# Mixture of experts: bounded row transfers and a pair ring of eight slots in a two-layer hybrid kernel

**Trace summary.** One profiled execution on the slowest core, in us unless ns is written; L12 is line 12 of the kernel. 1 busy time (PEld: TensorE's weight loads), 2 busy tenths in 40 slices (PEclk: granted clock), 3 DMA queues, 4 the chain that ended last, 5 costly groups with the idle time before them and its releaser, 6 DMA issues.

```text
span 1191.4 us, 25483 instructions
## 1 busy us (share of the span) xinstructions
PE 1158.4 (97%) x11675; PEld 886.9 (74%) x11675; DVE 282.2 (24%) x683; ACT 160.6 (13%) x345; POOL 53.4 (4%) x58
## 2 busy tenths in 40 slices
PE   7999899999999999999999999999999999999995
PEld 6889878888888888874587666667768876676651
DVE  5756544000000266442210110110110111011003
ACT  4416211000000125423000000000000000000001
POOL 0012000100000000000101000010010010000010
PEclk9999799999999999999999999999999999999999
DMA  9700095475100717668999999999999999999994
GB/s 344 292 1 2 3 372 210 145 279 177 54 1 1 301 55 308 281 276 330 399 425 422 427 424 424 424 422 424 425 423 424 424 424 425 424 423 425 424 419 188
DMA packets 65410, 359.48 MB, mean 302 GB/s; under 512 B 5160, under 2 KB 14896, under 8 KB 37392
## 3 DMA queue, kind: packets, MB, share of 16 engines
q1 hardware_dynamic: 61616, 347.26, 71.7%
q0 software_dynamic: 3232, 10.36, 2.2%
q10 hardware_dynamic: 448, 0.17, 0.1%
HBM read 350.94 MB, written 6.83 MB: 300 GB/s over the span
## 4 chain that ended last, share of the span: by engine, by line
PE 93%; DMA 4%; DVE 1%; issue 0%; ACT 0%; DVEq 0%; SPq 0%
PE ps L673 93%; DMA W<-in_moe 4%; DMA W<-in_l_w_in 0%; PE ps L735 0%; DVE W L1782 0%; DVE xn L2192 0%; PE ps L1062 0%; ACT S L1606 0%; DVE W L1808 0%; DVE S L1786 0%; ACT S L1381 0%; PE ps L1100 0%; DVE W L1817 0%; DVE W L1804 0%; DVE xn L2117 0%
## 5 line engine op out<-in xcount | busy, mean ns | idle before, releaser
L673 PE MATMUL ps<-W,S 128*32 128x352 f32 (+4 forms) x6904 | 562.8, 466 | 9.6 <-DMA W<-in_moe 5.8
L673 PEld LDWEIGHTS ps<-W,S 128*32 128x32 f32 (+2 forms) x6904 | 374.3, 111 | 177.1 <-issue 69.3
L673 PE MATMUL ps<-xn,W 128*128 128x256 f32 (+1 forms) x1392 | 307.6, 380 | 0.0
L673 PEld LDWEIGHTS ps<-xn,W 128*128 128x128 f32 (+1 forms) x1392 | 263.0, 190 | 39.9 <-issue 3.3
L2132 DVE TENSOR_TENSOR S<-S,ps 128x352 f32<-128x352 f32 x44 | 22.9, 521 | 532.8 <-ACT S L1548 529.5
L673 PE MATMUL ps<-S,W 128*128 128x256 f32 (+2 forms) x648 | 140.8, 375 | 7.0 <-DMA W<-in_l_w_in 7.0
L673 PE MATMUL ps<-S 128*32 128x352 f32 (+4 forms) x1520 | 133.5, 454 | 2.9 <-DMA S<-in_moe 2.5
L673 PEld LDWEIGHTS ps<-S,W 128*128 128x128 f32 (+2 forms) x648 | 117.4, 192 | 23.5 <-issue 8.0
L673 PEld LDWEIGHTS ps<-S 128*32 128x32 f32 (+1 forms) x1520 | 81.9, 113 | 39.1 <-issue 20.9
L1548 ACT ACTIVATE S<-ps 128x352 f32<-128x352 f32 x44 | 18.7, 462 | 557.4 <-PE ps L673 554.6
L1871 DVE TENSOR_TENSOR S<-S,ps 128x256 f32<-128x256 f32 x20 | 8.4, 421 | 194.6 <-ACT S L1458 194.6
(11 more groups left out here) (296 smaller groups left out, 406.2 us busy)
## 6 DMA issues: line engine op xcount, KB each, us to landing
W<-in_moe SPq DMA_DIRECT2D x116, 1408.0 KB, 27.5
W<-in_moe SPq DMA_DIRECT2D x60, 1024.0 KB, 28.3
S<-in_moe SPq DMA_DIRECT2D x28, 1024.0 KB, 28.7
W<-in_l_ffn_w SPq DMA_DIRECT2D x12, 2048.0 KB, 10.4
S<-in_moe SPq DMA_DIRECT2D x12, 1408.0 KB
W<-in_l_ffn_w SPq DMA_DIRECT2D x6, 1536.0 KB
W<-in_l_w_in SPq DMA_DIRECT2D x4, 2048.0 KB, 20.3
W<-in_l_w_out SPq DMA_DIRECT2D x2, 4096.0 KB, 23.2
```

What stands on the lines that cost most here:

```text
L673: return nc.tensor.matmul(o, l, r, start=start, stop=stop, **kw)
```

**Starting point.**

- time, median of 3 runs: 1195.6 us (1195.18 to 1196.11)
- the profiled execution, its own time: 1193.21 us
- its span: 1191.4 us
- PE busy: 1158.4 us (97%)
- DVE, ACT, POOL busy: 24%, 13%, 4%
- mean granted clock: 0.991
- weight transfers, issue to landing (median): 27.5 us (units), 28.3 us (pairs)

**Task.**

```python
logits = (xt @ w_router).astype(jnp.float32)
top_logit, top_idx = lax.top_k(logits, TOP_K)        # TOP_K = 2, N_EXPERTS = 8
gates = jax.nn.softmax(top_logit, axis=-1)
...
def expert_block(args):
    xb, e = args
    return swiglu(xb, w1[e], w3[e], w2[e])           # (silu(x @ w1) * (x @ w3)) @ w2, D_FF = 2816
...
y_slot = yb.reshape(P, D)[dest] * sorted_g[:, None].astype(xn.dtype)
out = jnp.zeros((T, D), xn.dtype).at[sorted_tok].add(y_slot)
```

**Change tried.** Rows of gathers and scatters whose index lies beyond a bound are not transferred. Empty slots now get such an index (`8 * T`, `16 * T` and `4 * T`-based ones), for the last expert's gather they keep row 0. The spare rows of `y_rows` are gone. The pair ring has eight slots in the first pass: slot 6 lies in `S`, over the one-hot matrices, and is first loaded once the indices have been read from them; slot 7 lies in `x`, the residual, and is first loaded once the residual has been transposed. ScalarE no longer writes a scaled copy of the tokens into `x`; only the further passes need it, and they read it back from `x_rows`. `rs` moves into `W`.

```diff
--- before.py
+++ after.py
@@ -38,7 +38,8 @@
 PAIRED = E * NB
 USLOTS = 10
 OVER_SLOTS = 6
-DSLOTS = 6
+DSLOTS = 8
+OVER_PAIRS = 6
 GATHERS = ((0, 1), (1, 4), (4, 8))
 SMALL = (1, 7)
 SMALL_CAP = 64
@@ -63,7 +64,7 @@
 RANKS, FIRST_KEY, SHORT, CAPS = [PICK + 40 + E * i for i in range(4)]
 ROWS_LAST = PICK + 40 + 4 * E
 NCONST = ROWS_LAST + P
-YROWS = 2 * T + 1 + P // 4 + P // 2
+YROWS = 2 * T + 1
 
 
 def constants():
@@ -90,8 +91,8 @@
     c[:, TOK], c[:, TOK + 1] = p + 1, p + 1 + P
     c[:, QUARTER], c[:, SIDE] = p // 32, p // 64
     c[:, EVEN], c[:, ODD] = (p // 32) % 2 == 0, (p // 32) % 2 == 1
-    c[:, SPARE6] = 2 * (2 * T + 1 + P // 4) + p - p // 64
-    c[:, SPARE7] = 4 * (2 * T + 1) + p - p // 32
+    c[:, SPARE6] = 8 * T
+    c[:, SPARE7] = 16 * T
     c[:, EPS] = 1e-6
     c[:, EPS + 1] = 1e-5 * HD
     s, t = s % L, np.arange(L)[None, :]
@@ -125,13 +126,13 @@
         x = sb("x", [P, KD, T])
         xn = sb("xn", [P, KD, T])
         SN = 12900
-        SLOT9, PAIR4, PAIR5 = 12384, 8288, 10336
+        SLOT9, PAIR4, PAIR5, PAIR6 = 12640, 8544, 10592, 6496
         S = sb("S", [P, SLOT9 + 8 * QN])
         cf = sb("cf", [P, NCONST])
         lm = sb("lm", [P, 2 * L], U8)
         vec = sb("vec", [P, NV])
         misc = sb("misc", [P, 96])
-        rs = sb("rs", [P, T])
+        rs = W[:, RC + RS * D:RC + RS * D + T]
         ps = ctx.enter_context(nc.psum_tensor("ps", [P, 8, 512], F32))
 
         def view(buf, start, pattern, /, **dims):
@@ -269,16 +270,18 @@
         OH = view(S, take(CH * E * SLOTS), "p (c e s) -> p c e s", c=CH, e=E, s=SLOTS)
         xtok = xn[:, :, :].rearrange("p (c k) t -> p c (k t)", c=CH)
         xsc = x[:, :, :].rearrange("p (c k) t -> p c (k t)", c=CH)
+        xback = view(S, SLOT9, "p (c n) -> p c n", c=CH, n=D)
         rowsel = S[:, at - CH * E * SLOTS:at - CH * E * SLOTS + E * SLOTS].rearrange("p (b s) -> p b s", s=32)
         xmv = SG[:, :, :].rearrange("p (c e) t -> p c (e t)", c=CH)
         landed, turned = SG[:, 0:3, :].rearrange("p e t -> p (e t)"), SG[:, 3:6, :].rearrange("p e t -> p (e t)")
         UN = 2 * 4 * QN
-        assert at <= PAIR4
+        assert at <= PAIR6 + 2 * D <= PAIR4
         slots = [W[:, UN * i:UN * (i + 1)] for i in range(9)] + [S[:, SLOT9:SLOT9 + UN]]
         w13 = [slot.rearrange("p (w q n) -> p w q n", w=2, q=4, n=QN) for slot in slots]
         xg_over = view(W, UN * OVER_SLOTS, "p (e k s) -> p e k s", e=E, k=KD, s=SLOTS)
         at1 = UN * 9
-        w2t = [W[:, at1 + 2 * D * i:at1 + 2 * D * (i + 1)] for i in range(4)] + [S[:, at:at + 2 * D] for at in (PAIR4, PAIR5)]
+        w2t = [W[:, at1 + 2 * D * i:at1 + 2 * D * (i + 1)] for i in range(4)] + [S[:, at:at + 2 * D] for at in (PAIR4, PAIR5, PAIR6)]
+        w2t += [x[:, :, :].rearrange("p k t -> p (k t)")]
         at1 += 2 * D * 4
         ye = W[:, at1:at1 + D]
         rt = W[:, at1 + D:at1 + D + 128].rearrange("p (n e) -> p n e", n=16)
@@ -312,7 +315,7 @@
 
 
         in_x, in_con, in_late = sem("in_x"), sem("in_con"), sem("in_late")
-        in_d = [sem(f"in_d{i}") for i in range(7)]
+        in_d = [sem(f"in_d{i}") for i in range(7)] + [in_x]
         in_win = in_d[0:7]
         in_wo0 = sem("in_wo0")
         in_u = [sem(f"in_u{i}") for i in range(9)] + [in_late]
@@ -322,6 +325,7 @@
         stored = sem("stored")
         in_x2, in_win2, in_small0 = in_xm, in_z, in_wo1
         in_m, IM0 = in_con, 32
+        in_xr, XR0 = in_xm, 32
 
         dve_seq, act_seq, pool_seq = sem("dve_seq"), sem("act_seq"), sem("pool_seq")
 
@@ -387,6 +391,16 @@
                 before += len([v for v in range(UNITS) if unit_slot(m, v) == s])
             return 16 * (before + u // (OVER_SLOTS if n else USLOTS) + 1)
 
+        def pair_slot(n, v):
+            return v % (OVER_PAIRS if n else DSLOTS)
+
+        def pair_in(n, v):
+            s = pair_slot(n, v)
+            before = D_BASE
+            for m in range(n):
+                before += len([i for i in range(PAIRED) if pair_slot(m, i) == s])
+            return 16 * (before + v // (OVER_PAIRS if n else DSLOTS) + 1)
+
         def adds(n, e):
             return 0 if n == 0 else ADDS + (2 * E + 2) * (n - 1) + 2 * e
 
@@ -519,7 +533,7 @@
             def load_d(n, v):
                 p, i = divmod(v, NB)
                 src = chosen_rows(u2, p, i, NB) if p else u2[v]
-                sp.dma_start(w2t[(PAIRED * n + v) % DSLOTS], src).then_inc(in_d[(PAIRED * n + v) % DSLOTS], 16)
+                sp.dma_start(w2t[pair_slot(n, v)], src).then_inc(in_d[pair_slot(n, v)], 16)
 
             def refill_unit(n, u):
                 ahead = OVER_SLOTS if n else USLOTS
@@ -532,14 +546,18 @@
                     refill_unit(n, g * KD + k)
 
             def refill_down(n, pair):
-                if pair + DSLOTS < PAIRED:
+                ahead = OVER_PAIRS if n else DSLOTS
+                if pair + ahead < PAIRED:
                     sp.wait_ge(m_d, PAIRED * n + pair + 1)
-                    load_d(n, pair + DSLOTS)
+                    load_d(n, pair + ahead)
 
             def first_refills():
                 for g in range(STAGES):
                     for k in range(KD):
                         refill_unit(0, g * KD + k)
+                        if g * KD + k == KD - 1:
+                            sp.wait_ge(ix_done, IX0 + 1)
+                            load_d(0, 6)
                         if g * KD + k == LAST:
                             sp.wait_ge(m_u, LAST + 1)
                             sp.dma_start(wrow, A["wf"].broadcast_to([P, D])).then_inc(in_wf, 16)
@@ -579,6 +597,9 @@
             sp.wait_ge(wo_done, 8)
             load_d(0, 1)
             load_d(0, 2)
+            sp.wait_ge(tk_done, 4)
+            sp.wait_ge(mean_done, 4)
+            load_d(0, 7)
             sp.wait_ge(flag_done, 1)
             over = sp.value_load(flag[0:1, 0:1], min_val=0, max_val=1)
             read_experts()
@@ -591,8 +612,13 @@
                     for i in range(OVER_SLOTS):
                         load_u(n, i)
                     sp.wait_ge(m_d, NB * E * n)
-                    for v in range(DSLOTS):
+                    for v in range(OVER_PAIRS):
                         load_d(n, v)
+                    if n == 1:
+                        sp.wait_ge(m_add, adds(1, 0))
+                        sp.wait_ge(pool_io, 16 * 11)
+                        for c in range(CH):
+                            sp.dma_start(xback[:, c, :], x_rows[1 + P * c:1 + P * (c + 1), :]).then_inc(in_xr, 16)
                     refills(n)
                 sp.wait_ge(m_u, UNITS * PASSES)
                 sp.dma_start(wrow, A["wf"].broadcast_to([P, D])).then_inc(in_wf, 16)
@@ -644,7 +670,8 @@
                     pool.wait_ge(xg_done, XG0 + e - 1)
                 for b in tiles(0, 2 * e):
                     nc.gpsimd.indirect_dma_start(landed[:, T * b:T * (b + 1)], None, x_rows.rearrange("r (i n) -> (r i) n", i=4),
-                                                 bass.IndirectOffsetOnAxis(ap=gidx[:, 3 * e + b:3 * e + b + 1], axis=0)).then_inc(g_in, 16)
+                                                 bass.IndirectOffsetOnAxis(ap=gidx[:, 3 * e + b:3 * e + b + 1], axis=0),
+                                                 bounds_check=4 * (T + 1) - 1, oob_is_err=False).then_inc(g_in, 16)
 
             pool.wait_ge(xs_done, XS0 + CH)
             for c in range(CH):
@@ -656,10 +683,10 @@
             for e in range(E - 1):
                 pool.wait_ge(m_yout, e + 1)
                 nc.gpsimd.indirect_dma_start(y_rows.rearrange("r (h n) -> (r h) n", h=2), bass.IndirectOffsetOnAxis(ap=sidx[:, 0, e:e + 1], axis=0),
-                                             ye[:, 0:512], None).then_inc(y_sent, 16)
+                                             ye[:, 0:512], None, bounds_check=2 * YROWS - 1, oob_is_err=False).then_inc(y_sent, 16)
                 if e not in SMALL:
                     nc.gpsimd.indirect_dma_start(y_rows.rearrange("r (h n) -> (r h) n", h=4), bass.IndirectOffsetOnAxis(ap=sidx[:, 1, e:e + 1], axis=0),
-                                                 ye[:, 512:768], None).then_inc(y_sent, 16)
+                                                 ye[:, 512:768], None, bounds_check=4 * YROWS - 1, oob_is_err=False).then_inc(y_sent, 16)
                 if e + 3 < E:
                     gather(e + 3)
             pool.wait_ge(y_sent, sents(E - 1))
@@ -1133,7 +1160,7 @@
                 e0, e1 = GATHERS[i]
                 pe.wait_ge(oh_done, 2 * n + (1 if i == 0 else 2))
                 if n:
-                    pe.wait_ge(xs_done, XS0 + CH)
+                    pe.wait_ge(xs_done, XS0 + 2 * CH)
                 o, w = (e1 - e0) * SLOTS, KD * n * len(GATHERS)
                 for k in range(KD):
                     if i == 0:
@@ -1185,7 +1212,7 @@
                         pe.wait_ge(m_yout, E)
                     for i in range(2):
                         h = half(i)
```

(21 more changed lines are left out.)

**Predicted.** Two limits side by side: TensorE almost without pause, transfers at 424 GB/s. Transfers end up to 10 us earlier (6.7 ring, 3.5 rows); TensorE gains at most its 8.3 us of waits, 7.5 taken: 1188.1 us, range 1185.3 to 1192.8.

**Effect.** Run time stayed within half a per cent, down by 0.19%.

| | median | runs | ratio to before (95%) | profiled span |
|---|---|---|---|---|
| before, same chips | 1195.59 us | 8 | | 1191.4 us |
| changed | 1192.54 us | 8 | 0.9981 (0.9972 to 0.9990) | 1191.5 us |

The change is worth 0.19%, about 2.3 us by the ratio (3.05 by the two medians), and not 7.5. The two profiled executions have nearly the same span: the one of the kernel before, at 1193.21 us, is 2.4 us under its median. Single executions of either kernel differ by 4 to 5 us, so the size of the gain is read from the ratio and the traces are used for where things happen.

The account below looks back on a forecast made before the run.

Parts of the forecast that it names:

- the rows: Software queue: empty slots left out by the bounds, estimated at 1.4 MB, so 3.5 us of transfer time.
- the ring: Pair loads at the end: two more 1 MB slots, last loads issued two pairs earlier, up to 6.7 us of transfer time.
- at the end it gives up to 6.7 us of transfer time: Last transfers: 5.2 MB took 18.9 us, would take 12.2 at 424 GB/s if issued two pairs earlier.
- the added wait for the indices has no cost: DMA queue early on: the wait holds back refills of a few units, but the backlog covers it; no cost expected.
- the backlog of some 27 us: Weight queue at the wait for the indices: queued transfers of some 27 us were to cover the held-back refills.
- My way to slower: Wait for the indices: backlog runs dry, some 5 us lost, about 1199 us; chance of slower by over 0.2%: 0.03.
- TensorE's 8.3 us of waits: TensorE's waits for expert weights, put in the last 40 us: 8.3 us as the most to gain, 7.5 taken.

**Why the prediction was wrong.**

The forecast was a gain of 7.5 us, to 1188.1 us; 2.3 us (by the ratio) came. The measured 1192.54 us still lies inside the stated range (to 1192.8), but by the width of the range: of the two terms that the forecast rests on, the rows had their size and the ring gave next to nothing. (Below, a unit is a weight transfer of 1408 KB and a pair one of 1024 KB.)

**The main cause.** From 600 us to about 1160 us the kernel is bound by the volume that the DMA engines move at 424 GB/s, and behind that by engines that lag; the ring of eight pairs takes nothing from that volume and does not help those that lag. With the ring alone the kernel took 1194.58 us against 1194.87 before (ratio 0.9995, 0.9985 to 1.0005); with the bounds on the rows and without the ring 1191.59 us against 1194.66 (ratio 0.9971, 0.9960 to 0.9982). The whole change, 1192.54 us against 1195.59 (0.9981, 0.9972 to 0.9990), is the gain of the bounds and, within the error, no more. Even with the new wait moved to a later place and two pairs moved back behind the last unit, the kernel with the ring was only 1.3 us better by the ratios than that without it (0.9960, 0.9946 to 0.9973; the intervals overlap).

**The step that failed.** The term "at the end it gives up to 6.7 us of transfer time" measured 0.6 us (-0.6 to 1.8, from the ratio of the ring alone, with the cost of its new wait in it). I had read the last 20 us before, where the DMA engines moved 360, 350, 218 and 105 GB/s, as starvation: the last pair was issued only at 1164.82 us, so with two more slots the 5.2 MB would pass at 424 GB/s and up to 6.7 us be won. The late issue was there, but it did not set the end. With the new wait and the load behind it four units later in the queue and two pairs moved behind the last unit, the last issue was done by 1149.02 us, 16 us earlier, and from 1160 us the share still fell over 0.79, 0.55 and 0.35 to 0.02: for 7 us it stood at 0.52, some eight of sixteen engines. The last pairs came 2.43 to 2.45 us apart, and 3.68 where the 512 KB for the final norm stand between them. One engine's part of a pair takes 2.47 us at a sixteenth of 424 GB/s, and its part of the 512 KB 1.24 us, so some engines lag behind the others in the weight transfers, and the last of them sets the end. The kernel before shows the same: a share of 0.52 from 1170 to 1177 us, and last pairs begun at 1173.99, 1176.46 and 1178.91 us. That engines lag is read from share and spacing; no view shows the single engines.

With all rows of experts 1 to 7 left out the same shape stayed, so the bytes of the rows are not its cause; which engines lag, and why, stays open. One candidate that no run varied is the queue that loads instructions: 93 packets with 1.52 MB take 0.5% of 16 engines' span, by estimate 95 us of one engine's time, where the share missing from 1160 us to the last pair at 1175.83 is some 120 (an estimate too, from the four stretches). The Trainium skill (DMA: Bandwidth & Descriptors, "Latency and other measured facts") says that engines 7 and 15 are usually slower, with the software queue's descriptor rings as a best guess at the cause. The trace differs in number, as about eight engines are late at first (0.52) and 2.4 at the last (0.15). Leaving out the rows, with their 3232 packets still there, did not take the lag away, so no run here tests that guess.

**The idle time of the DMA engines is what a ring can use.** The load into the residual's room runs in 530 to 540 us, where the queue had been nearly idle (129 GB/s instead of 23): 1.06 MB, 2.5 us. I had not counted that. It is the only gain of the ring that the traces show, and the next point spent it.

**That the added wait for the indices has no cost was wrong.** I took the backlog of some 27 us, a median over the whole experts' stage, for that of the first ten units, where the queue has hardly filled. SyncE issued nothing from 565.7 to 576.16 us, and the rate was 269 and 203 GB/s in 570 to 580 us, where it had been 368 and 388: 1.42 MB, 3.3 us. From 540 to 600 us the changed kernel moved 366 GB/s instead of 391. With that wait and load four units later, the time was 1190.89 us against 1194.66 (0.9966, 0.9954 to 0.9978), some 1.8 us better by the ratios; the two intervals just overlap. My way to slower, that the backlog runs dry there, thus came true in its mechanism, with some 3 us in place of 5; its 1199 us is not the sum of its own terms (1195.6 less the 3.5 of the rows and plus 5 is 1197.1).

**The rows were right in size.** I estimated 1.4 MB and 3.5 us; the software queue moved 1.38 MB less, 3.3 us at 424 GB/s, and with the bounds and no ring the gain was 3.5 us by the ratio. Leaving all rows out shows the same exchange: 3.71 MB less and 8.3 us less.

**TensorE's 8.3 us of waits were no bound.** I took them as the most that can be gained. In the changed kernel they turned into 10.9 us. With that wait later and two pairs behind the last unit the span was 3.1 us shorter than before (1188.3 us against 1191.4) though TensorE waited 10.6 us for transfers, and with all rows left out the gain was 13.4 us by the ratio, more than 8.3, with 5.6 us of waits still there. So the waits that the profile puts down to transfers do not measure what can be won; the kernel before has another 3.0 us in seven stops that it puts down to nothing, and the rest stays open.

What the waits did in the changed kernel: two more pairs stood ahead of the last unit, which came at 1161.94 us instead of 1155.31, and instead of ten short waits TensorE had three, one of 6.34 and one of 3.76 us among them. After the first its granted clock fell to 0.84, 0.82 and then 0.55; the last unit and four pairs took 11.9 us (1161.94 to 1173.84), where at full clock the next three pairs took 1.72 us each and a unit 2.4, in sum 9.3. These 2.6 us are not lost in full: with the two pairs back behind the last unit the clock stood at 1.00 from 1160 us on and the last unit came 7.8 us earlier, and the time was 1191.68 us against 1194.66 (0.9973, 0.9962 to 0.9983), within the error of the changed kernel's ratio. TensorE then waited 10.9 us again, 5.8 of them for the pairs behind the last unit. My first theory behind the result, that the last unit sets the end, fell with that.

**What to carry to other kernels.**

Here the DMA engines stood at a share of 1.01 for 550 us, and a deeper ring was worth only the idle time that its first loads filled; in such a kernel count bytes, not slots, and put those loads where the queue is idle. A thin share at the end does not show that issues come late: compare the time of the last issue with that of the thinning, and the spacing of the last arrivals with one engine's part of a transfer. In a queue that issues everything in order, a new wait is charged at the backlog of that moment, not at the median of the stage. And an account of bytes that fits the medians is to be held against the spans of its own traces too.

**What the runs showed of the hardware.**

- With the deeper ring the issue itself took longer. In the changed kernel the issues from 1107 to 1148 us took 2 to 5 us each and a unit issued at 1122.32 was there 39.6 us later; in the kernel before the median issue from 1000 us on took 0.33 us, and the median from issue to landing was 27.5 us. That the transfers outstanding are the reason is argued from this, not shown by itself. The rate was 424 GB/s in both, so it cost no bandwidth, but the chain of waits then names SyncE.
- Bytes of later transfers pass while an earlier one is not complete. In the changed kernel six pairs (6.3 MB) stood behind the last unit, which TensorE got at 1161.94 us, but from 1160 to 1180 us the engines moved only 4.4 MB in all (393, 234, 211 and 38 GB/s), so a good part of the pairs had passed ahead of the unit's last bytes; none of them was waited for. The Trainium skill (DMA: Bandwidth & Descriptors, "Queues, rings and completion order") says that completion is not first in, first out for one issuing engine, as a later transfer that is complete says nothing of an earlier one's part on other engines. The trace agrees in so far as bytes ran ahead; that one of these weight transfers was complete before an earlier one, no run here shows.
- A row beyond the bound is still a packet, but costs next to nothing. The software queue has 3232 packets with none, with 1.38 MB or with all 5.09 MB of the rows left out, while the packets under 512 B grow from 5160 to 5484 and 6408; the time saved was that of the bytes at 424 GB/s, within the error.
- About half of the sixteen DMA engines end the long stream of weights here some 7 us after the others, as read from the share (no view shows single engines): it stands at 0.52 for 7 us in the kernel before (214 GB/s, 1170 to 1177 us), and at 0.52 in that with the last issue 16 us earlier (218 GB/s, 1166 to 1173 us).
